# Norms and softmax in two parts, and a new order around the fold, in a hybrid decoder block

### What is the reference?

```python
h = rms_norm(x, norm_mix)
b_a, c_a, u_a, u_p, q_x, g_a, g_p, g_x = split(h @ w_in)
y_a = (b_a * causal_depthwise_conv(c_a * u_a, conv_w)) @ w_conv_out
y_p = per_group_map(multiscale_causal_pool(u_p), w_pool) * pool_scale
y_x = memory_cross_attention(q_x, rms_norm(mem, norm_mem), w_kv) @ w_xattn_out
x = x + (sigmoid(g_a)*y_a + sigmoid(g_p)*y_p + sigmoid(g_x)*y_x) @ w_out
h = rms_norm(x, norm_ffn)
x = x + (silu(h @ w_gate) * (h @ w_up)) @ w_down
return rms_norm(x, norm_final)
```

### Which lines change?

The norm and the softmax become objects with two parts. A norm's first part is the sum of squares and the square root on ACT, and its second part is the reciprocal and the scaling on DVE. The softmax's first part is the score matmuls, the maximum and the exponentials, and its second part is the reciprocal and the multiplication. `Pipe.step` ends the oldest piece (its transposes), runs the second part of the piece begun in the step before, and then begins a new one. The norms 6 and 7 of half 1, with the transposes around them, leave the fold; convolution chunk 4 comes before the v projection, and the scores of half 0 are spread over chunks 5 to 7 in place of 4 to 7. The fold of the first output group runs in one piece after chunk 5. The x tiles 0 to 2 for the residual are loaded before the merge of half 0 in place of behind it. At the start the first weight load waits for x tile 0 in place of tile 2, and the blocks of the first two projections alternate with norms and transposes.

```diff
-        return (hbi, i, H.hf)
+        return Soft(c, ex, ek)
+    class Soft:
+        def finish(self):
+            # reciprocal, next_hb, multiplication: as before
+            return hbi
...
-    def c_norm(src, skeys):
-        c = cols(1)
-        b = sq(src, skeys, c)
-        rstd(c, 1)
-        scale(hbt(b)[:, :], [b.key()], src, skeys, c, 0)
-        return b
+    class Norm:
+        def __init__(self, src, skeys, then=None):
+            self.c = cols(1)
+            self.src, self.skeys, self.then = src, skeys, then
+            self.b = sq(src, skeys, self.c)
+            c = self.c
+            act(lambda e: e.activation(out=stat[:, 32 + c:33 + c], in_=stat[:, c:c + 1], func=AF.Sqrt, bias=EPS,
+                                       scale=1.0 / D), [("st", c)], [("st", 32 + c)])
+        def finish(self):
+            c = self.c
+            dve(lambda e: e.reciprocal(out=stat[:, 64 + c:65 + c], in_=stat[:, 32 + c:33 + c]), [("st", 32 + c)],
+                [("st", 64 + c)])
+            scale(hbt(self.b)[:, :], [self.b.key()], self.src, self.skeys, c, 0)
+            if self.then:
+                self.then()
+            return self.b
+    class Pipe:
+        def step(self, i=None):
+            if self.b:
+                self.end(*self.b.pop(0))
+            if self.a:
+                o, k = self.a.pop(0)
+                self.b.append((o.finish(), k))
+            if i is not None:
+                self.a.append((self.begin(i), i))
...
-    cs[0] = conv_slots(0, (kXs(2), kXs(5), kXs(7)))
+    cs[0] = conv_slots(0, (kXs(0), kXs(5), kXs(7)))
...
-        u.block(0)
+    uc[0].block(0)
     a_step(6)
+    uc[1].block(0)
     a_step(7)
     a_step(8)
-    for u in uc:
-        u.block(1)
-    while pend:
-        a_trans(*pend.pop(0))
+    uc[0].block(1)
+    a_trans(*pend.pop(0))
+    uc[1].block(1)
+    a_trans(*pend.pop(0))
...
-    conv_units(0, H0, 2, cs[1], [bn(0), bn(1), bn(2)])
-    conv_units(0, H0, 3, cs[1], [bn(3), seq(b_trans, bn(4)), seq(b_trans, bn(5))])
+    conv_units(0, H0, 2, cs[1], [bs(0), bs(1), bs(2)])
+    conv_units(0, H0, 3, cs[1], [bs(3), bs(4), bs(5)])
     cs[2] = conv_slots(2)
-    a_fold(ws["q"], {0: b_trans, 2: seq(b_trans, bn(6)), 4: b_trans, 5: bn(7), 7: b_trans})
-    kv_proj(ws["v"], vT, "vT", b_trans)
-    b_trans()
+    a_fold(ws["q"], {})
     cs[3] = conv_slots(3)
+    conv_units(0, H0, 4, cs[2], [bs(6), bs(7), bs()])
+    bp.step()
+    kv_proj(ws["v"], vT, "vT")
     sP0, sX0 = slot_load(w_pt_d[0]), slot_load(w_xo_d[0])
-    for j in range(4, 8):
-        k = 2 * (j - 4)
...
-        conv_units(0, H0, j, cs[j // 2], [f0, f1, f2])
+    tiles = [[0, 1, 2], [3, 4, 5], [6, 7, None]]
+    for j in range(5, 8):
+        conv_units(0, H0, j, cs[j // 2], [(lambda k=k: sp.step(k)) for k in tiles[j - 5]])
+        if j == 5:
+            folded = fold_g(0, sP0, sX0)
...
-    merge(0, H0, folded)
...
     for i in range(3):
         o_load(0, i)
+    merge(0, H0, folded)
```

More of the change, by code:

```diff
@@ L405, in score, with __init__, score_t @@
                 kB(b, 2) + [("sm", c)], ek + [("sm", c + 4 + h)])
[L406 to L413, removed]
-        return (hbi, i, H.hf)
-    def score_t(s):
-        hbi, i, hf = s
+        return Soft(c, ex, ek)
+    class Soft:
+        def __init__(self, c, ex, ek):
+            self.c, self.ex, self.ek = c, ex, ek
+        def finish(self):
+            c, ex, ek = self.c, self.ex, self.ek
+            dve(lambda e: e.reciprocal(out=sm[:, c + 8:c + 12], in_=sm[:, c + 4:c + 8]),
+                [("sm", c + 4 + h) for h in range(4)], [("sm", c + 8)])
+            hbi = next_hb()
+            pr = hbt(hbi)
+            rb = sm[:, c + 8:c + 12].unsqueeze(2).broadcast_to((P, 4, 256))
+            dve(lambda e: e.tensor_tensor(out=pr.rearrange("p (h m) -> p h m", h=4),
+                                          in0=ex[:, 0:D].rearrange("p (h m) -> p h m", h=4), in1=rb, op=ALU.mult),
+                ek + [("sm", c + 8)], [hbi.key()])
+            return hbi
+    def score_t(hf, hbi, i):
         transpose(hbi, V_PT[hf][0][:, :, i * P:(i + 1) * P], V_PT[hf][1])
@@ L561, in o_tile, with __init__ @@
         spd(x1_scr[hf, i], xb(q), kX(q), [("x1s", hf, i)])
-    def c_norm(src, skeys):
-        c = cols(1)
-        b = sq(src, skeys, c)
-        rstd(c, 1)
-        scale(hbt(b)[:, :], [b.key()], src, skeys, c, 0)
-        return b
+    class Norm:
[15 more added lines that the diff above has]
+    class Pipe:
+        def __init__(self, begin, end):
+            self.begin, self.end = begin, end
+            self.a, self.b = [], []
+        def step(self, i=None):
[6 more added lines that the diff above has]
+                self.a.append((self.begin(i), i))
     def c_trans(b, i, on_dve=False):
@@ L688, in b_load, with b_begin, b_end, bs @@
         spd(xb(i % 4), x_d[HALO + TM + i * P:HALO + TM + (i + 1) * P, :], [], kX(i % 4))
[L690 to L702, removed]
+    def b_begin(i):
+        return Norm(xb(i % 4), kX(i % 4), (lambda: b_load(i + 4)) if i + 4 < NT else None)
+    def b_end(b, i):
         transpose(b, HB[:, :, i * P:(i + 1) * P], kA(A_H, 8), on_dve=(i % 2 == 0))
[L705 to L709, removed]
+    bp = Pipe(b_begin, b_end)
+    def bs(i=None):
+        return lambda: bp.step(i)
     kv_proj(ws["k"], kT, "kT")
@@ L716, in build_program @@
     ws["v"] = [slot_load(w_kv_d[4 + g]) for g in range(4)]
-    conv_units(0, H0, 2, cs[1], [bn(0), bn(1), bn(2)])
-    conv_units(0, H0, 3, cs[1], [bn(3), seq(b_trans, bn(4)), seq(b_trans, bn(5))])
+    conv_units(0, H0, 2, cs[1], [bs(0), bs(1), bs(2)])
+    conv_units(0, H0, 3, cs[1], [bs(3), bs(4), bs(5)])
     cs[2] = conv_slots(2)
-    a_fold(ws["q"], {0: b_trans, 2: seq(b_trans, bn(6)), 4: b_trans, 5: bn(7), 7: b_trans})
-    kv_proj(ws["v"], vT, "vT", b_trans)
-    b_trans()
+    a_fold(ws["q"], {})
     cs[3] = conv_slots(3)
+    conv_units(0, H0, 4, cs[2], [bs(6), bs(7), bs()])
+    bp.step()
+    kv_proj(ws["v"], vT, "vT")
     sP0, sX0 = slot_load(w_pt_d[0]), slot_load(w_xo_d[0])
[L726 to L733, removed]
-    for j in range(4, 8):
-        k = 2 * (j - 4)
[L736 to L742, removed]
-        conv_units(0, H0, j, cs[j // 2], [f0, f1, f2])
+    sp = Pipe(lambda i: score(H0, i), lambda b, i: score_t(0, b, i))
+    tiles = [[0, 1, 2], [3, 4, 5], [6, 7, None]]
[3 more added lines that the diff above has]
+            folded = fold_g(0, sP0, sX0)
     load_gain(0, 2)
     def s_tail():
-        if s_pend:
-            score_t(s_pend.pop(0))
+        sp.step()
     def merge(hf, H, first):
@@ L767, in merge @@
                     folded = fold_g(g + 1, sPn, sXn)
+    for i in range(3):
+        o_load(0, i)
     merge(0, H0, folded)
@@ L774, in build_program, with o_begin @@
     sO = [slot_load(w_out_d[q]) for q in range(4)]
[L775 to L779, removed]
+    def o_begin(i):
         o_tile(0, i, sO)
[L781 to L786, removed]
+        return Norm(xb(i % 4), kX(i % 4), (lambda: o_load(0, i + 3)) if i + 3 < NT else None)
+    op = Pipe(o_begin, lambda b, i: c_trans(b, i))
     cs = [conv_slots(0), conv_slots(1), None, None]
-    order = [[0, 1, 2], [3, 4, 5], [6, 7], []]
+    order = [[0, 1, 2], [3, 4, 5], [6, 7, None], [None]]
     for j in range(4):
-        bt = [(lambda i=i: o_step(i)) for i in order[j]]
-        if j == 3:
-            bt = [lambda: c_trans(*c_pend.pop(0))] * 2
+        bt = [(lambda i=i: op.step(i)) for i in order[j]]
         conv_units(1, H1, j, cs[j // 2], bt)
@@ L797, in build_program @@
             cs[3] = conv_slots(3)
+    sp = Pipe(lambda i: score(H1, i), lambda b, i: score_t(1, b, i))
+    tiles = [[0, 1, None], [2, 3, None], [4, 5, None], [6, 7, None]]
     for j in range(4, 8):
-        k = 2 * (j - 4)
-        conv_units(1, H1, j, cs[j // 2], [(lambda k=k: s_step(H1, k)), None, (lambda k=k: s_step(H1, k + 1))])
+        conv_units(1, H1, j, cs[j // 2], [(lambda k=k: sp.step(k)) for k in tiles[j - 4]])
     merge(1, H1, None)
@@ L845, in ffn @@
                 q = cq.pop(0)
-                cp.append((c_norm(T[q][:, 0:D], [("T", q)]), c - NF + 6))
+                n_ = Norm(T[q][:, 0:D], [("T", q)])
+                cp.append((n_.finish(), c - NF + 6))
         if hf == 0:
@@ L879, in ffn @@
                         q2 = cq.pop(0)
-                        cp.append((c_norm(T[q2][:, 0:D], [("T", q2)]), nxt[0]))
+                        cp.append((Norm(T[q2][:, 0:D], [("T", q2)]).finish(), nxt[0]))
                         nxt[0] += 1
```

### What did one profiled run look like?

One profiled execution on the slowest core, in us unless ns is written; L12 is line 12 of the kernel. 1 busy time (PEld: TensorE's weight loads), 2 busy tenths in 40 slices (PEclk: granted clock), 3 DMA queues, 4 the chain that ended last, 5 costly groups with the idle time before them and its releaser, 6 DMA issues.

```text
span 1193.7 us, 15186 instructions; the slowest of 8 cores (1185.7 to 1193.7 us)
## 1 busy us (share of the span) xinstructions
PE 1141.8 (96%) x5852; PEld 559.1 (47%) x5852; DVE 478.9 (40%) x486; ACT 326.1 (27%) x514; POOL 74.3 (6%) x144
## 2 busy tenths in 40 slices
PE   4797899999999799999999999999999999999997
PEld 2466455554544344444444444444444444444443
DVE  4454454454564454554446552211324321211222
ACT  4344345222221234443212111111524221111111
POOL 2011000001011001000010000100100000000000
PEclk9898999999999899999999999999999999999999
DMA  9999624163575929422354374699964354300132
GB/s 238 200 194 214 114 52 89 46 96 80 102 117 120 236 106 196 105 54 37 70 106 68 51 140 149 136 196 172 190 118 160 106 123 72 53 1 1 36 106 106
DMA packets 35382, 135.88 MB, mean 114 GB/s; under 512 B 4187, under 2 KB 4187, under 8 KB 34800
## 3 DMA queue, kind: packets, MB, share of 16 engines
q0 software_dynamic: 20160, 77.64, 39.2%
q1 hardware_dynamic: 15008, 57.03, 14.2%
q10 hardware_dynamic: 144, 0.26, 0.1%
HBM read 185.27 MB, written 23.07 MB: 175 GB/s over the span
## 4 chain that ended last, share of the span: by engine, by line
PE 82%; DVE 6%; ACT 4%; issue 4%; DMA 3%; DVEq 0%; SPq 0%; ACTq 0%; another core or an unknown queue 0%; POOLq 0%
PE ps L228 81%; ACT tmp L402 2%; DMA arena<-x 2%; DVE tmp L378 2%; DVE smx L399 1%; PE ps L341 1%; DVE tmp L371 1%; DMA ring<-w_in 1%; ACT tmp L375 1%; ACT hb L317 1%; DVE hb L411 1%; DVE hb L329 0%; DVE arena L383 0%; ACT L402 0%; DVE arena L560 0%
## 5 line engine op out<-in xcount | busy, mean ns | idle before, releaser
L228 PE MATMUL ps<-hA,ring 128*128 128x512 bf16 (+1 forms) x2496 | 511.5, 365 | 18.9 <-DMA ring<-w_in 7.5
L228 PEld LDWEIGHTS ps<-hA,ring 128*128 128x128 bf16 x2496 | 244.3, 98 | 277.8 <-issue 21.7
L228 PE MATMUL ps<-arena,ring 128*128 128x512 bf16 (+1 forms) x1600 | 333.2, 368 | 5.4 <-DVE arena L560 4.6
L228 PEld LDWEIGHTS ps<-arena,ring 128*128 128x128 bf16 x1600 | 156.3, 98 | 174.0 <-issue 8.9
L228 PE MATMUL ps<-arena 128*128 128x512 bf16 x832 | 182.2, 379 | 0.0
L579 DVE TENSOR_TENSOR arena<-ps,tmp 128x1024 bf16<-128x1024 f32 x44 | 53.9, 1225 | 228.3 <-PE ps L228 220.3
L228 PEld LDWEIGHTS ps<-arena 128*128 128x128 bf16 x832 | 80.9, 98 | 95.3
L575 ACT ACTIVATE tmp<-ps 128x1024 f32<-128x1024 f32 x44 | 45.1, 1024 | 253.8 <-PE ps L228 253.7
L446 DVE TENSOR_TENSOR tmp<-tmp 128x1024 f32<-128x1024 f32 (+6 forms) x40 | 49.2, 1231 | 58.0 <-ACT tmp L436 55.5
L228 PE MATMUL ps<-ring,arena 128*128 128x512 bf16 x256 | 57.9, 379 | 1.4 <-DVE arena L560 0.7
L218 POOL DMA_DIRECT2D ring<-w_in x48 | 25.5, 539 | 458.5 <-PE ps L228 272.7
(11 more groups left out here) (79 smaller groups left out, 624.2 us busy)
## 6 DMA issues: line engine op xcount, KB each, us to landing
ring<-w_in POOLq DMA_DIRECT2D x48, 512.0 KB, 12.8
ring<-w_gate_up POOLq DMA_DIRECT2D x44, 512.0 KB, 14.0
arena<-x SPq DMA_DIRECT2D x32, 512.0 KB, 11.2
tmp<-x_scr SPq DMA_DIRECT2D x24, 512.0 KB, 5.5
x_scr<-arena SPq DMA_DIRECT2D x16, 512.0 KB, 2.9
out<-tmp SPq DMA_DIRECT2D x15, 512.0 KB, 2.9
arena<-w_down POOLq DMA_DIRECT2D x2, 2816.0 KB, 49.7
ring<-w_kv POOLq DMA_DIRECT2D x8, 512.0 KB, 23.7
```

What stands on the lines that cost most here:

```text
L228: ins = e.matmul(o, l, r, start=s0, stop=s1)
```

### What were the times without the change?

| | before |
|---|---|
| time, median of 3 runs | 1196.17 us (1195.28 to 1416.59) |
| time of the profiled execution | 1195.28 us |
| its span, slowest core | 1193.7 us |
| spans of the 8 cores | 1185.7 to 1193.7 us |
| granted TensorE clock, mean | 0.991 |
| busy: PE, DVE, ACT, POOL | 1141.8, 478.9, 326.1, 74.3 us |
| software DMA queue (weights), share of 16 engines | 39.2% |

### Did it help?

Run time went up by 0.56%.

| | before | after |
|---|---|---|
| time, median | 1195.3 us (5 runs, from 1194.62) | 1202.25 us (5 runs, from 1202.04) |
| ratio of after to before, 95% interval | | 1.0056 (1.0040 to 1.0072) |
| time of the profiled execution, span of its slowest core | 1195.28, 1193.7 us | 1202.12, 1200.6 us |
| PE busy | 1141.8 us | 1146.8 us |
| granted clock, mean | 0.991 | 0.987 |

The kernel became 0.56% slower, about 7 us.

A forecast was written before the change was run, and what follows sets the result against it. TensorE was taken to bound the kernel, so only its gaps could be won: 6 + 5 + 8 + 2 = 21 us, and 1196 - 21 = 1175 us, range 1165 to 1188.

The forecast's parts named there:

- Behind the first merge: After the first merge: x tiles loaded before it end the wait for the residual addition; 8 of 10.9 us won.
- The start: At the kernel's start: first weights, released by the first x tile instead of the third, land earlier; 2 us won.
- The fold and half 0's attention: From 90 to 210 us: norms out of the fold win 6 of 9.8 us, later softmax normalization 5 of 6.7.
- should return most of the gap: From 90 to 120 us: taking half 1's norms out of the fold wins 6 of 9.8 us, gap and clock.
- DVE's next conv work no longer stands behind the exponentials: Three softmax stretches, 120 to 210 us: normalization a slot later frees DVE's convolution work; 5 of 6.7 us won.
- strongest way to the slower side: Conv 4, ahead of the v projection, waits 23 us for weights and the clock loses 3; total about 1207 us.
- Half 1's attention: The attention of half 1: hardly any gap left to win, so no term in the sum.

### Why was the prediction wrong?

The prediction was 1175 us, 21 us below the kernel before, between 1165 and 1188; measured were 1202.25 us, a ratio of 1.0056. Its four terms went like this.

**Behind the first merge, 8 us expected: right.** The forecast was that TensorE would no longer wait for the residual addition (5.3 us before) once the x tiles are loaded before the merge. That wait is gone, and the stretch from the first output tile to half 1's first score fell from 82.54 to 73.42 us, with the clock at 1.00 in place of 0.96. That is 9.1 us. The split of the norms is not what did it: with the split undone the stretch took 72.63 us. No run changed the loads of x alone.

**The start, 2 us expected: right.** The k projection began 2.3 us earlier, at 56.99 in place of 59.31 us; the mean over the eight cores went from 57.7 to 55.4 us, again 2.3. The wait of 7.5 us for the first weights is gone on five cores and 4 to 5 us long on three; on the profiled core a wait of 5.2 us for transposed x stands in its place.

**The fold and half 0's attention, 6 + 5 us expected: wrong, and the main cause of the outcome.** From the k projection to the merge the stretch took 158.8 us in place of 147.4, a loss of 11.4 us where a gain of 11 was forecast: 5.9 us more idle time and 5.5 us more busy time at a lower clock. Two steps failed.

The first was that taking the norms out of the fold "should return most of the gap". In the fold itself it did: TensorE waited 6.7 us there before and not at all after. What the forecast left out is what the norms meet in their new place. A chunk of the convolution has three places for small pieces, one behind each of its units. A norm begun in the first place has its second part in the middle place, on DVE behind 5.2 us of the convolution's work, and its transposes on TensorE only one unit of 3.6 us later. So transposes waited 3.71, 3.68, 3.22 and 2.58 us for norms, 13.2 us in all, and the matmuls behind the first such wait ran partly at the lower clock level (6.14 us for a unit that otherwise takes 3.72).

The second was that "DVE's next conv work no longer stands behind the exponentials" would return 5 of the 6.7 us of softmax gaps. DVE did stop standing there: its waits for the exponentials in half 0's attention fell from 23.3 to 7.7 us. But TensorE's waits in that stretch only went from 6.8 to 6.1 us, since now the second part stands behind the convolution's work, and the new place of the first output group's fold has a wait of 3.5 us of its own. The three differences (-6.7, +13.2, -0.7) make the 5.9 us of idle time to within 0.1.

Taking away the new waits alone does not bring the time back, because a second cost comes up behind them. Chunk 4 now came ahead of the v projection and needed its weights earlier, while the DMA engines were busy all the time (share 1.03 to 1.04 until 120 us). Four runs show it. "Later" means that transposes come one place further behind the second part, "v first" that the v projection stands ahead of chunk 4 again:

| | ratio to before | k projection to merge |
|---|---|---|
| the changed kernel | 1.0056 | 158.8 us |
| transposes later | 0.9978 | 159.1 us |
| v first | 1.0031 | 156.9 us |
| both, the last two transposes moved into chunk 5 | 0.9870 | 149.0 us |

In this stretch either repair alone gives back at most 1.9 us, and both give 9.7 of the 11.4. With later transposes alone TensorE reached chunk 4 sooner and waited 7.4 us for its weights, and 3.4 us for the last norm; with v first alone all four waits for norms, 13.2 us, stayed. In the run with both, the wait for weights was 3.1 us and that for the last norm was gone, so part of its gain belongs to the moved transposes; the two were not run apart. The prediction had named a wait of chunk 4 for a whole transfer, 23 us, as its strongest way to the slower side. In the changed kernel TensorE waited for no weights there; the wait shows only once the other is taken away, and then as 7.4 us.

**Half 1's attention: a term that was put at nothing.** The prediction said that it had hardly any gap left to win. It did not ask what it could lose. The tiles there went into the first two places of each chunk in place of the first and third, with the second part behind the convolution's work, and six waits of together 6.0 us at the transposes arose. The stretch took 101.10 us in place of 94.36; with all transposes one place later it took 94.25, with those of the norms alone later 101.28. So this loss of 6.7 us is the distance of the softmax's transposes from its second part.

The account closes: -2.3 at the start, +11.4 in half 0, -9.1 behind the merge, +6.7 in half 1's attention make 6.7 us, against 6.9 between the two profiled spans.

The split as such was not the fault. With the second part run at once again, in the same order of TensorE's instructions, the ratio was 1.0185; with the second part moved ahead of the convolution's work on DVE, two runs took 1213 and 1217 us. In both DVE stands for ACT inside a softmax (4.06 us in one row), and the convolution's work behind it, with the next tile's softmax, starts later.

Even with both repairs the stretch of half 0 takes 149.0 us and not less than the 147.4 before, so no run here got any of the 11 us forecast for fold and softmax. The gain of that kernel, 13.6 us between the profiled spans, is in the main 4.2 us at the start (2.2 in the mean over the cores) and 9.9 us at the output tiles, less 1.6 us in half 0. Whether the first group's fold in one block costs the rest was only partly shown: spread again, beside later transposes, the kernel came from 0.9978 to 0.9948.

What holds chunk 4's weights up stays open, but the traces point at one transfer. With later transposes the weights of its second and third unit were asked for 9.5 and 8.3 us earlier than in the changed kernel, and landed about 6 us later. In between lies the 2 MB store of the folded query weights, which SyncE issues when the fold is done: at 98.6 us there, before those weights had landed, and at 107.7 us in the changed kernel, when both had. While it ran, SyncE's queue took 44% of the engines' time and the weights' queue 62%, where just before it in the changed kernel these were 21% and 82%. In each of the nine traces one pair of neighbouring loads of projection weights landed 7 to 11 us apart during this store. So a fold that ends sooner also starts the store sooner, ahead of the weights. The Trainium skill, "DMA: Bandwidth & Descriptors", section "Queues, rings and completion order", says that each DMA engine takes turns between the queues that have work for it. The trace agrees in that both queues are served at once there, with these shares; no run here takes the store away or moves it alone.

### What carries over to other kernels?

When work is split so that a later engine need not wait, count the distance from the second part to its consumer in the queue of the engine that runs it, with everything that stands before it there, and not in places of the program. Before an order is changed in a stretch where the DMA engines are busy throughout, ask when the weights for the piece pulled ahead can land; if no wait for them shows, another wait may be hiding it, and taking that one away can itself move the transfers, so that only a run without both tells. And a stretch without gaps can still lose: check each place that a shared helper changes, not only those with something to win.

### What did the runs show of the hardware?

Weights that were asked for earlier came later here. From 68 to 115 us a transfer of 512 KB took 17.7 us in the median from issue to landing in the changed kernel, and 33.3 us in the kernel with later transposes, which issued the same six transfers sooner, all but the first. For chunk 4's second unit the issue moved from 86.0 to 76.5 us, and the landing from 104.0 to 110.1. First the changed kernel, then the other (DMA issues of that stretch: count, KB each, median us to landing):

```profile
ring<-w_in POOLq DMA_DIRECT2D x6, 512.0 KB, 17.7
```

```profile
ring<-w_in POOLq DMA_DIRECT2D x6, 512.0 KB, 33.3
```

The queues over the 9 us before the 2 MB store in the changed kernel (98.6 to 107.6 us), and while the store ran in the other (98.6 to 113.1 us): packets, MB, share of 16 engines.

```profile
q0 software_dynamic: 351, 1.28, 82.4%
q1 hardware_dynamic: 144, 0.52, 20.6%
```

```profile
q0 software_dynamic: 436, 1.59, 62.0%
q1 hardware_dynamic: 171, 2.15, 44.1%
```

A wait of TensorE costs more than its length where the clock falls in it. Behind the wait of 3.71 us a unit took 6.14 us in place of 3.72, which adds 2.4 us, with the granted clock at 0.59 over the first and 1.00 over the second; in half 0 about half of the loss (5.5 of 11.4 us) was busy time at a granted clock of 0.94 in place of 0.98. The Trainium skill, "TensorE: Matmul & The Clock Gate", Part 1, says that the clock is gated to one of two levels by how busy the engine was; the trace agrees, with those two durations for the same work.
